# HGRN2 output norm: its VectorE half is issued one block later

## The diff under test

`finish` of the backward pass now issues only the ScalarE and TensorE work and returns a function with the eight VectorE operations and the store to Y. The loop calls that function in the next block, behind the first core tile and before that tile's pointwise stage; for the last block it is called after the loop. The inverse root of each head is kept until then in the block's own `ofb` buffer, whose content is no longer needed; the squares get two buffers in turn; `yb` has one buffer in place of two. `loadsB(oi + 1)`, which refills `ofb`, `gbb` and `vtb`, moves from the head of the block to behind the deferred function, in both directions.

```diff
--- before.py
+++ after.py
@@ -854,9 +854,8 @@
         kets = [al(4 * 384, BF16) for _ in range(2)]
         scm = [al(512, BF16) for _ in range(2)]
         ob = [al(W, parts=P) for _ in range(2)]
-        o2 = al(512, parts=P)
-        rs = al(512, parts=P)
-        yb = [al(W, BF16, parts=P) for _ in range(2)]
+        o2s = [al(512, parts=P) for _ in range(2)]
+        yb = [al(W, BF16, parts=P) for _ in range(1)]
         tmpS = al(384, parts=P)
         Qv = self.Q.rearrange("(h d) t -> d h t", d=96)
         GBv = self.GB.rearrange("(h d) t -> d h t", d=96)
@@ -1030,18 +1029,24 @@
                 if d == 0:
                     self.dma(OFv[:, :, c0:c0 + n], v3(o_)[:, :, 0:n], reads=[o_], writes=[self.tkOF])
                     return
-                y_ = yb[oi % 2]
+                y_ = yb[0]
                 g_ = gbb[oi % 2]
+                rs4 = v3(ofb[oi % 2])
                 for hh in range(4):
-                    self.act(o2[:, 0:n], v3(o_)[:, hh, 0:n], AF.Square, [o_], [o2])
+                    o2b = o2s[hh % 2]
+                    self.act(o2b[:, 0:n], v3(o_)[:, hh, 0:n], AF.Square, [o_], [o2b])
                     pn = self.ps()
-                    self.mm(pn[0:P, 0:n], [(self.ones[0:P, 0:P], o2[:, 0:n])], [self.cst, o2], [pn])
-                    self.act(rs[:, 0:n], pn[0:P, 0:n], AF.Ln, [pn, self.epsb], [rs], scale=1.0 / 96.0, bias=self.epsb[0:P, :])
-                    self.act(rs[:, 0:n], rs[:, 0:n], AF.Exp, [rs], [rs], scale=-0.5)
-                    self.tt("dve", rs[:, 0:n], rs[:, 0:n], v3(o_)[:, hh, 0:n], ALU.mult, [rs, o_], [rs])
-                    self.stt("dve", v3(y_)[:, hh, 0:n], rs[:, 0:n], prm[0:P, P_BNW + hh:P_BNW + hh + 1], v3(g_)[:, hh, 0:n], ALU.mult, ALU.mult,
-                             [rs, prm, g_], [y_])
-                self.dma(Yv[:, :, c0:c0 + n], v3(y_)[:, :, 0:n], reads=[y_], writes=[self.tkY])
+                    self.mm(pn[0:P, 0:n], [(self.ones[0:P, 0:P], o2b[:, 0:n])], [self.cst, o2b], [pn])
+                    self.act(rs4[:, hh, 0:n], pn[0:P, 0:n], AF.Ln, [pn, self.epsb], [ofb[oi % 2]], scale=1.0 / 96.0, bias=self.epsb[0:P, :])
+                    self.act(rs4[:, hh, 0:n], rs4[:, hh, 0:n], AF.Exp, [ofb[oi % 2]], [ofb[oi % 2]], scale=-0.5)
+
+                def dvepart():
+                    for hh in range(4):
+                        self.tt("dve", rs4[:, hh, 0:n], rs4[:, hh, 0:n], v3(o_)[:, hh, 0:n], ALU.mult, [ofb[oi % 2], o_], [ofb[oi % 2]])
+                        self.stt("dve", v3(y_)[:, hh, 0:n], rs4[:, hh, 0:n], prm[0:P, P_BNW + hh:P_BNW + hh + 1], v3(g_)[:, hh, 0:n], ALU.mult, ALU.mult,
+                                 [ofb[oi % 2], prm, g_], [y_])
+                    self.dma(Yv[:, :, c0:c0 + n], v3(y_)[:, :, 0:n], reads=[y_], writes=[self.tkY])
+                return dvepart
 
             loadsA(0)
             loadsB(0)
@@ -1049,9 +1054,9 @@
                 f()
             transposes(0)
             loadsA(1)
+            late = None
             for oi in range(N):
                 loadsA(oi + 2)
-                loadsB(oi + 1)
                 stages = pw_stages(oi + 1)
                 c0, nt, n = geom(oi)
                 tiles = list(range(nt)) if d == 0 else list(range(nt - 1, -1, -1))
@@ -1062,11 +1067,18 @@
                     if pend is not None:
                         pend()
                     pend = fin
+                    if ti == 0:
+                        if late is not None:
+                            late()
+                            late = None
+                        loadsB(oi + 1)
                     for f in stages[ti * per:(ti + 1) * per]:
                         f()
                 pend()
                 transposes(oi + 1)
-                finish(oi)
+                late = finish(oi)
+            if late is not None:
+                late()
         self.release(m_b)
 
     def phase_o(self, l):
```

## The computation

```python
def _gla_chunked(q, k, v, logf, s0, want_out):     # chunks of 64 tokens
    ...
    G = jnp.cumsum(logf, axis=2)
    G_last = G[:, :, -1]
    k_end = k * jnp.exp(G_last[:, :, None] - G)
    chunk_kv = jnp.einsum('bnchd,bnchv->bnhdv', k_end, v)
    decay = jnp.exp(G_last)
    def step(S, inp):
        dec, kv = inp
        return dec[..., None] * S + kv, S
    S_fin, S_starts = lax.scan(step, s0, ...)
    ...
    qg = q * jnp.exp(G)
    kg = k * jnp.exp(-G)
    scores = jnp.einsum('bnchd,bnshd->bnhcs', qg, kg)
    scores = jnp.where(mask, scores, 0.0)
    o = jnp.einsum('bnhcs,bnshv->bnchv', scores, v) + jnp.einsum('bnchd,bnhdv->bnchv', qg, S_starts)

def _hgrn2_mixer(feats_ctx, feats_lat, norm_w, need_ctx_out):
    ...
    g = norm_w.astype(jnp.float32).reshape(B_HEADS, B_DV)
    def head_norm(o):
        o = o * lax.rsqrt(jnp.mean(o * o, axis=-1, keepdims=True) + EPS) * g
        return o.reshape(o.shape[0], o.shape[1], B_WIDTH)
    y_lat = head_norm(ol_f + fl(ol_b))

# in the layer loop:
y = jnp.concatenate([ya_l * jax.nn.silu(p[1]), yb_l * jax.nn.silu(p[6]), yc_l * jax.nn.silu(p[9])], axis=-1)
x = x + (g[:, None] * (y.astype(x.dtype) @ w_out[l])).astype(x.dtype)
```

## The kernel as it stood

| | |
|---|---|
| median of 3 (lowest to highest) | 4558.74 us (4554.63 to 4569.33) |
| profiled execution: time, span of its slowest core | 4552.69 us, 4551.2 us |
| PE busy | 2221.0 us, 49% |
| DVE busy | 2049.8 us, 45% |
| ACT busy | 1675.6 us, 37% |
| granted TensorE clock, mean of the cores | 0.684 to 0.691 |
| granted clock in 1850 to 2200 us | 0.50 |

### One profiled run, no edit

How to read it: one execution, slowest core, us unless ns; L and a number is a source line. 1 busy time by engine, 2 the same in 40 slices (tenths; PEclk the granted TensorE clock), 3 DMA queues, 4 the chain that set the end, 5 groups by cost and what they waited for, 6 DMA issues and landing times.

```text
span 4551.2 us, 42553 instructions; the slowest of 8 cores (4506.2 to 4551.2 us)
## 1 busy us (share of the span) xinstructions
PE 2221.0 (49%) x11648; PEld 1182.3 (26%) x11648; DVE 2049.8 (45%) x3025; ACT 1675.6 (37%) x2518; POOL 12.1 (0%) x84
## 2 busy tenths in 40 slices
PE   3836776675132133333276678879033133233347
PEld 1433333333010122212132444444010022212223
DVE  1012232223566686666522222221566688666635
ACT  1023333342466343333111444443066544333212
POOL 0000000000000000000000000000000000000000
PEclk9758888898565555555587799899566555555578
DMA  7332233222211323223187222221311132323156
GB/s 243 121 113 79 96 108 109 96 68 89 110 40 39 79 70 83 56 56 73 44 276 266 92 67 95 66 82 61 111 59 69 39 82 60 80 56 71 34 184 231
DMA packets 216664, 438.47 MB, mean 96 GB/s; under 512 B 18994, under 2 KB 124978, under 8 KB 210418
## 3 DMA queue, kind: packets, MB, share of 16 engines
q1 hardware_dynamic: 168628, 375.56, 26.6%
q10 hardware_dynamic: 47808, 60.19, 4.2%
HBM read 272.75 MB, written 162.92 MB: 96 GB/s over the span
## 4 chain that ended last, share of the span: by engine, by line
DMA 28%; DVE 26%; ACT 16%; issue 14%; PE 12%; SPq 2%; ACTq 1%; DVEq 1%; POOL 0%; POOLq 0%
ACT arena L268 15%; DVE arena L271 14%; PE ps L296 9%; DMA X<-arena 5%; DVE arena L280 3%; DMA SGB<-arena 3%; DMA SGF<-arena 3%; DVE arena L277 3%; DMA Q<-arena 3%; DMA SGA<-arena 2%; DMA arena<-AX 2%; DVE arena L931 2%; DMA GB<-arena 2%; DVE arena L286 2%; SPq L115 2%
## 5 line engine op out<-in xcount | busy, mean ns | idle before, releaser
L296 PE MATMUL ps<-arena 128*96 128x512 bf16 (+10 forms) x7024 | 1806.2, 415 | 1259.0 <-ACT arena L268 739.6
L296 PEld LDWEIGHTS ps<-arena 128*128 128x128 bf16 (+5 forms) x7024 | 829.3, 125 | 2201.9 <-issue 1739.9
L268 ACT ACTIVATE arena<-arena 96x512 f32<-96x512 f32 (+9 forms) x1006 | 861.4, 906 | 1046.2 <-DVE arena L271 218.1
L271 DVE TENSOR_TENSOR arena<-arena 96x384 f32<-96x384 f32 (+10 forms) x730 | 663.0, 921 | 856.9 <-ACT arena L268 779.4
L268 ACT ACTIVATE arena<-ps 96x512 f32<-96x512 f32 (+7 forms) x746 | 396.3, 542 | 1182.5 <-PE ps L961 316.6
L268 ACT ACTIVATE arena<-ps,arena 128x128 bf16<-128x128 bf16 (+2 forms) x560 | 304.5, 564 | 453.8 <-PE ps L296 161.3
L1011 PE MATMUL ps<-arena 128*96 128x128 bf16 x544 | 151.2, 319 | 461.4 <-DVE arena L286 461.4
L280 DVE SCALAR_TENSOR_TENSOR arena<-arena 128x512 f32<-128x512 f32 (+3 forms) x358 | 321.6, 909 | 101.8 <-ACT arena L268 58.3
L277 DVE TENSOR_SCALAR arena<-ps,arena 128x128 bf16<-128x128 bf16 x272 | 93.5, 344 | 597.4 <-ACT arena L268 318.4
L271 DVE TENSOR_TENSOR arena<-ps,arena 128x512 f32<-128x512 f32 (+2 forms) x336 | 228.6, 684 | 241.2 <-DMA X<-arena 136.0
L961 PE MATMUL ps<-arena 96*128 96x96 bf16 x544 | 49.3, 277 | 414.5 <-DVE arena L271 414.5
(11 more groups left out here) (27 smaller groups left out, 680.3 us busy)
## 6 DMA issues: line engine op xcount, KB each, us to landing
arena<-X SPq DMA_DIRECT2D x98, 512.0 KB, 8.3
X<-arena SPq DMA_DIRECT2D x66, 512.0 KB, 3.0
arena<-w_mod SPq DMA_DIRECT2D x16, 1536.0 KB, 7.2
arena<-x SPq DMA_DIRECT2D x32, 512.0 KB, 4.7
out<-arena SPq DMA_DIRECT2D x32, 512.0 KB, 3.3
arena<-w_in SPq DMA_DIRECT2D x16, 864.0 KB, 6.9
arena<-w_in SPq DMA_DIRECT2D x32, 432.0 KB, 6.6
XC<-arena SPq DMA_DIRECT2D x6, 2176.0 KB, 7.0
```

The source lines that it names most:

```text
L268: self.S.op("act", lambda e: e.activation(**kw), reads, writes)
L271: self.S.op(eng, lambda e: e.tensor_tensor(out=out, in0=in0, in1=in1, op=op), reads, writes)
L296: ins = e.matmul(out, lhsT=l, rhs=r, start=(start and i == 0), stop=(stop and i == n - 1))
```

## Expected

VectorE was taken to bound the core tiles of each backward block. Per layer 7 x 4.1 + 2.5 + 5 = 36 us more, 72 for both, and 4628 us was predicted, in a range of 4608 to 4642.

## On the chip

The kernel now needs 1.6% more time.

The changed kernel takes 4626.92 us (median of 10 runs, 4612.52 to 4654.81) against 4557.51 us for the kernel before, measured again beside it. The ratio is 1.0155, 95% interval 1.0131 to 1.0179. The forecast was 4628 us in a range of 4608 to 4642.

The account below looks back on a forecast made before the run.

Parts of the forecast that it names:

- The gain: Start of the next block's core tiles: first mask no longer waits behind the last head's pair, saving 2.5 us per full block.
- The price: Core tiles: all eight deferred operations cost about 1.67 us per head, 6.6 us per full block.
- The end of the pass: After the last block: nothing overlaps the four pairs, three of which used to be hidden, costing 5 us.
- The 256-wide block: The 256-wide block of the backward pass: about 2.5 us more net, against 4.1 us for a full block.
- The sum: Both backward passes: seven full blocks, the 256-wide block and the end add 36 us per layer, 72 for both.
- What was said to stay as it was: Backward pass: matmul and ScalarE chain, loads (needed some 40 us later) and the clock, 0.50, do not change.
- The strongest way to the other side: Core tiles: VectorE slack hides the deferred operations, only 2.5 us per block counts, about 4525 us; faster by over 0.3%: 0.04.

## Review

### Why the prediction was right

The mechanism was the one forecast, with one reason missing. The forecast was that only the last head's two operations lay on the path, and that the change puts all eight where VectorE is the bound.

**The main cause of the slowdown** is that the change moves hidden VectorE work into the half of a block in which VectorE sets the pace. A block of the backward pass has some 29 us of core tiles, in which VectorE works almost without a gap, and some 21 us of norm and transposes, in which a chain of ScalarE and TensorE decides and VectorE has time to spare. Of the eight VectorE operations of the norm, six ran in that spare time: with all eight taken out of the kernel before, a full block became only 2.55 us shorter (48.15 against 50.70 us). Deferred into the next block they all stand in line. With the eight operations taken out, the two backward passes last 849.3 us, whether the rest is built as before or as after the change. The operations add 49.2 us to that in their old place and 116.2 us in the new one. The difference of 67.0 us stands beside 69.4 us between the medians (4557.51 and 4626.92 us). Of the 67.0 us, 44.1 remain when each head's result has a tracked buffer of its own, and are the price of the place; the other 22.9 us come from the one shared buffer.

**What each part was put at, and what it measured.**

- The gain, the next block's first mask no longer waiting for the last head's pair, was put at 2.5 us per full block. From the start of the scores matmul to the mask it took 3.33 us before and 0.74 us after: 2.59 us.
- The price, eight operations in the core tiles, was put at 6.6 us per full block. They take 6.51 us, but the second mask comes only 6.17 us later behind the first (10.42 us after it, 4.25 us before), because VectorE had lost 0.36 us there to the second tile's scores. That is the one slack the forecast did not count. A full block lost 3.7 us (54.38 against 50.71 us from store to store, as 2236.42 less 1910.15 and 2202.93 less 1898.69, over six blocks) and not 4.1.
- The end of the pass was put at 5 us: 5.5 us, from 6.00 to 11.49 us between the last exponential and the next phase's first load. The forecast's reason, that nothing overlaps the four pairs there, is incomplete: it is the shared buffer that keeps them from overlapping. With a buffer for each head, still deferred, it took 6.03 us.
- The 256-wide block was put at 2.5 us. What is left of the first pass's growth, 32.9 - 7 x 3.7 - 5.5, is some 1.5 us, a remainder and not a measurement of its own.
- The sum was put at 36 us per layer. The passes grew by 32.9 and 34.1 us.

That 4628 us came within 1.1 us of the median is luck. The sum was 5 us too large for the two layers; the 72 us added to the 4558.74 us of before would give 4630.7, and the forecast says 4628 without a reason for the 2.7 us; the medians differ by 2.4 us more than the passes; and the measured interval, 1.0131 to 1.0179, is 22 us wide.

**What was said to stay as it was, stayed.** The granted clock is 0.50 in these passes before and after, VectorE is busy for 278 us of each pass in both, and the later loads show no cost: a first pass with them and one without them, both without the eight operations, take 424.8 us, and with the operations in place no engine waited for a DMA between 1870 and 2220 us.

**The strongest way to the other side**, that the core tiles had slack enough to hide the operations, is ruled out. With the four pairs spread over the four tiles the kernel took 4624.29 us (ratio 1.0141, 1.0098 to 1.0184), and the pairs behind the second, third and fourth tile delayed what follows by their full 1.46, 1.45 and 1.45 us. The passes were 9.3 us shorter together than with the lump, about what the waits between the pairs had cost.

**The shared buffer is the smaller part, a third.** The scheduler tracks whole buffers, so all four heads' operations wait for one another, and at the end of the pass the first of them waits for the last head's exponential. With a tracked buffer for each head the kernel took 4611.99 us and the two passes 942.6 us: 22.9 us less than the 965.5 of the change, and still 44.1 us more than the 898.5 of before. In the first pass, where 11.1 us came back, 5.5 us did so at its end and 4.4 us in its seven full blocks (53.75 against 54.38 us each).

**Deferring by itself is not what costs.** With only the last head's pair deferred, the one pair that was on the path, and the buffers otherwise as before, the kernel took 4535.29 us, ratio 0.9952 (0.9937 to 0.9967) to the kernel before. A block pays 1.46 us for the pair in the core tiles and gets 2.59 us back at the mask, and 0.36 us of a wait is filled.

The Trainium skill, Perfetto Trace Analysis, section Optimization Strategy, says that a kernel whose most-contended engine changes over time may gain from interleaving its regimes. The trace agrees that there are two regimes here, but the change carried VectorE work from the one where VectorE idles to the one where it binds, which is the wrong way round.

### What to carry to other kernels

Before deferring work to overlap it, look at what its engine does at both ends. Here the engine idled between the operations, so only the last head's pair delayed anything, and only that pair was worth moving; the destination was bound by the same engine, and what was moved there was paid for all but in full (0.36 us per block was slack). Look too at what a deferred result shares a tracked buffer with: one buffer for four heads cost a third of the loss, and all of it at the end of the pass. A loss or gain per block is best read as a difference of starts (here scores matmul to mask, and store to store), since the busy times of the engines in the pass were equal to 0.3% in a kernel 1.55% slower.

### What the runs showed of the hardware

A semaphore wait between two operations of VectorE had a price of its own here. With the wait for the operation before it, a multiplication started 0.85 us after the start of the 0.75 us operation ahead of it (2067.58 to 2068.43); without, 0.67 us after (2063.90 to 2064.57), before that one's record had ended. The Trainium skill, VectorE: DVE Perf Modes, section The DRAIN you can't avoid, states that eight copies took the same time with a semaphore after each as with one after the last. The runs here differ from it, for a multiplication behind an operation of another kind, both of 96x512: 0.18 us per wait, and 0.56 us for the three such waits in a lump of eight operations (6.51 against 5.95).
